# Level 16 to 32 of a blocked triangular inverse on 32-row blocks with compact V and X, the full V laid out by one masked product on GpSimd, and the fourth tile's mean square moved ahead

### Which function is being tuned?

```python
h = rms_norm(x, norm_w[l])                        # mean square of every row, 1024 rows
proj = jnp.einsum('bsd,de->bse', h, w_in[l])
...
# gated_delta_rule, 4 heads of 128 channels, chunks of 64 rows:
a_strict = jnp.where(tri_strict, jnp.einsum('bhnid,bhnjd->bhnij', k_beta, k) * gamma, 0.0)
eye = jnp.eye(CHUNK, dtype=q.dtype)
rhs = jnp.concatenate([v_beta, k_beta * jnp.exp(g)[..., None]], axis=-1)
sol = lax.linalg.triangular_solve(a_strict + eye, rhs, left_side=True, lower=True)
```

### Which lines change?

The first level is done on the four 32-row diagonal blocks of each head. V and X are held compact (`V32`, `X32`: 128 rows x 4 heads x 32) up to 32x32 blocks, so the spreading, both transposes and the update of X work on 128x128 or 128x64 elements. The 8 instructions of 64 columns of each of the two steps become 32 instructions of 16 columns on 32x32 blocks. The mask `um` and its product on GpSimd are gone: the copy of Y on ScalarE is scaled by a column that keeps the odd blocks only. GpSimd lays V out in full (`place_V`) once the 32x32 blocks are there, and ScalarE copies two blocks of X (`place_X`). V and X in full are cleared once. At the start `mean_square(3)` goes ahead of `scale_rows(2)`, and the second half of tile 2 is scaled by ScalarE, as that of tile 3 was. All places of the table are laid anew.

```diff
-            def level_mask(t):
-                pool.wait_ge(u_ready.sem, u_ready.at(t))
-                if t > 0:
-                    pool.wait_ge(y_mm.sem, y_mm.at(t - 1, 1))
-                pool.tensor_tensor(um[:, :, :], U[:, t % U_RING, :, :], masks[:, :].unsqueeze(1).broadcast_to([P, HEADS, P]), ALU.mult)\
-                    .then_inc(um_ready.sem, 1)
+            def place_V(t):
+                pool.wait_ge(v32_ready.sem, v32_ready.at(t))
+                if t == 0:
+                    pool.wait_ge(consts_ready.sem, N_CONSTS + 1)
+                else:
+                    pool.wait_ge(vnew_mm.sem, vnew_mm.at(t - 1))
+                pool.tensor_tensor(V[:, :, :].rearrange("p h (b i) -> p h b i", i=SUB32), V32[:, :, :].unsqueeze(2).broadcast_to([P, HEADS, 4, SUB32]),
+                                   quad_of[:, :].unsqueeze(1).unsqueeze(3).broadcast_to([P, HEADS, 4, SUB32]), ALU.mult).then_inc(v_blocks.sem, 1)
...
+            for t in range(2, 4):
+                act.wait_ge(row_r_ready.sem, row_r_ready.at(t))
+                act.wait_ge((row_sq_act if t == 2 else row_sq_part).sem, 2 if t == 2 else 1)
+                act.activation(x_in[:, t, HALF:DM], x_in[:, t, HALF:DM], ACT.Copy, scale=row_r[:, t:t + 1]).then_inc(x_scaled_act.sem, 1)
...
             def take_Y(t, n):
                 act.wait_ge(y_mm.sem, y_mm.at(t, n))
+                if n == 1:
+                    act.activation(Y[:, 0:HEADS * BLK], PS[:, B_Y, 0:HEADS * BLK], ACT.Copy, scale=even_odd[:, 1:2]).then_inc(y_ready.sem, 1)
+                    return
...
+            def place_X(t):
+
+                act.wait_ge(x_ready.sem, x_ready.at(t, 1))
...
+                for q in range(2):
+                    r = slice(SUB32 * q, SUB32 * (q + 1))
+                    ins = act.activation(X[r, :, r], X32[r, :, :], ACT.Copy)
+                ins.then_inc(placed.sem, 1)
...
             def take_corners(t):
                 act.wait_ge(v_mm.sem, v_mm.at(t, 1))
+                act.wait_ge(v_blocks.sem, v_blocks.at(t))
...
             def level_Y(t):
-                pe.wait_ge(um_ready.sem, um_ready.at(t))
                 pe.wait_ge(x0_ready.sem, x0_ready.at(t))
...
-                each_head(lambda h: pe.matmul(PS[:, B_Y, h * CHUNK:(h + 1) * CHUNK], um[:, h, :], halves(X[:, h:h + 1, :], 4, 0),
-                                              start=True, stop=True), y_mm)
+                for h in range(HEADS):
+                    for q in range(4):
+                        r = slice(SUB32 * q, SUB32 * (q + 1))
+                        mm = pe.matmul(PS[r, B_Y, h * BLK:(h + 1) * BLK], U[r, t % U_RING, h, r], X32[r, h, 0:BLK], start=True, stop=True)
+                mm.then_inc(y_mm.sem, 1)
 
             def level_X(t):
                 pe.wait_ge(y_ready.sem, y_ready.at(t, 1))
-                each_head(lambda h: pe.matmul(PS[:, B_Y, HALF // 2 + h * CHUNK:HALF // 2 + (h + 1) * CHUNK], V[:, h, :], Y[:, h * CHUNK:(h + 1) * CHUNK],
-                                              start=True, stop=True), x_mm)
+                for h in range(HEADS):
+                    for q in range(4):
+                        r, cols = slice(SUB32 * q, SUB32 * (q + 1)), slice(h * BLK, (h + 1) * BLK)
+                        mm = pe.matmul(PS[r, B_Y, HALF // 2 + h * BLK:HALF // 2 + (h + 1) * BLK], V32[r, h, :], Y[r, cols], start=True, stop=True)
+                mm.then_inc(x_mm.sem, 1)
...
-            for t in range(4):
-                if t == 2:
-                    rest_of_squares()
+            for t in range(2):
                 scale_rows(t)
-                if t < 3:
-                    mean_square(t + 1)
+                mean_square(t + 1)
+            rest_of_squares()
+            mean_square(3)
+            scale_rows(2)
+            scale_rows(3)
...
             def update_X(t):
                 dve.wait_ge(x_mm.sem, x_mm.at(t, 1))
-                X_level = halves(X[:, :, :], 4, 0)
-                dve.tensor_tensor(X_level, X_level, blocks(PS[:, B_Y, HALF // 2:HALF], 4), ALU.subtract).then_inc(x_ready.sem, 1)
+                dve.tensor_tensor(X32[:, :, 0:BLK], X32[:, :, 0:BLK], blocks(PS[:, B_Y, HALF // 2:HALF // 2 + HEADS * BLK], 4), ALU.subtract)\
+                    .then_inc(x_ready.sem, 1)
```

More of the change, by code:

```diff
@@ L97 @@
 AT = {
[L98 to L110, removed]
[4 rows of a table removed]
[L115 to L155, removed]
+    "POOL lo": [662, 699],
+    "POOL ab": [923],
+    "POOL clear": [1371],
+    "POOL kp": [2384, 4620, 7493],
+    "POOL Vd": [3931, 4303, 4696, 5487, 6011, 6314, 7426, 7727],
@@ new lines @@
+    "POOL carry": [4354, 4673, 5470, 6366, 7007, 7463],
+    "POOL s": [5527, 5720, 5743, 6129, 7069, 7523, 7568, 7620, 8803],
+    "POOL late_lo": [8597, 8895, 9213, 9269, 9329, 9349, 9421, 9655, 9729, 9865, 9885, 9938, 10003, 10299, 10353, 10407, 10520,
+        10573, 10808, 10910, 11102, 11251, 11307, 11548, 11601, 11681, 11761, 11840],
+    "POOL own_lo": [9057],
+    "POOL o_pow": [9166],
+    "POOL yb_lo": [9672],
+    "POOL a_pow": [10278, 10637, 11005, 11203],
[4 rows of a table added]
+    "ACT channels": [878, 953, 1037, 1073, 2158, 2225, 2250, 2293, 3158, 3188, 3218, 3248, 4440, 4477, 4485, 4547],
@@ new lines @@
+    "ACT ab_w": [914],
+    "ACT tap0": [988, 1108, 1179, 1529, 2199, 2272, 2478, 2585, 3285, 3312, 3534, 3593, 3696, 3777, 4097, 4446, 4450, 4514, 4627,
+        4690],
+    "ACT ab": [1157, 1288],
+    "ACT ab_tok": [1369],
+    "ACT ab_exp": [1491],
+    "ACT tanh": [1506, 1770, 1793, 2031, 2551, 2611, 2875, 3266, 3931, 4151, 4179, 4202, 4225, 4329, 4950, 4952, 5054, 5138, 5217,
+        5371],
+    "ACT cum": [1719],
+    "ACT decays": [1911],
+    "ACT k_sq": [1936, 2054, 2076, 2099, 4114, 4283, 4360, 4510],
@@ new lines @@
+    "ACT kp_rows": [2328, 4565],
+    "ACT kp": [2372, 4612, 5676],
+    "ACT decay": [2431, 2667, 2845, 3019, 4519, 4887, 5170, 6095],
+    "ACT k_tail": [2563, 3627, 4288, 4782, 5417, 5922, 7317],
+    "ACT quads": [2634, 2818, 2978, 3121, 4848, 4994, 6034, 6223],
+    "ACT v_in": [3448, 4172, 4620, 5092, 5652, 6734, 7487, 8406],
+    "ACT qB": [3531, 3549, 3584, 3619],
+    "ACT Yc": [3835, 3925, 4082, 4145, 4281, 4472, 4616, 4685, 4962, 5161, 5285, 5677, 5765, 6025, 6110, 6246, 6732, 6971, 7395,
+        7445, 7505, 7595, 7865, 8394],
@@ new lines @@
+    "ACT Xd": [3910, 4400, 4934, 5493, 5968, 6759, 7423, 7767],
+    "ACT Vc": [3968, 4102, 4383, 4497, 4721, 4982, 5601, 5692, 6071, 6172, 6781, 7091, 7471, 7552, 7911, 8589],
+    "ACT v_new": [4167, 4587, 5233, 5732, 6351, 7277, 7691, 8657],
+    "ACT q_sq": [5047],
+    "ACT s": [5463, 5479, 5498, 5625, 6718, 6772, 6797, 6832, 8126],
+    "ACT s_sq": [5474, 5517, 5531, 5679, 6885, 6894, 7298, 7312, 8371],
+    "ACT z": [5796, 9486],
+    "ACT kT": [5820, 5849, 5874, 6853, 7811, 8002, 8054, 8101, 9295],
@@ new lines @@
+    "ACT v": [7712, 7723, 7758, 7789, 8978, 9056, 9059, 9248],
+    "ACT own_decay": [7838],
+    "ACT late_hi": [8576, 8625, 8678, 8731, 9151, 9176, 9223, 9271, 9318, 9327, 9334, 9342, 9389, 9463, 9652, 9661, 9685, 9811,
+        9861, 9864, 9866, 9869, 9885, 9908, 9971, 9995, 10018, 10089, 10157, 10194, 10331, 10417, 10490, 10513, 10536, 10615,
+        10767, 10800, 10879, 10910, 11071, 11094, 11117, 11179, 11204, 11382, 11517, 11540, 11563, 11586, 11609, 11660, 11683,
+        11706, 11729, 11752],
@@ L156 @@
+    "ACT own_hi": [9052],
+    "ACT o_squares": [9075],
+    "ACT exps": [9414, 9529, 9712, 9762, 10083, 10108, 10354, 10441],
+    "ACT gate": [9649, 9949, 10668, 11048],
+    "ACT yB": [9654],
+    "ACT pT": [9834, 10067, 10572, 10823],
+    "ACT PV": [10088, 10406, 10748, 11147],
+    "ACT o_sq": [10180, 10558, 10866, 11164],
     "ACT upB": [10278, 10308],
-    "ACT yA": [10759, 10948, 11226],
+    "ACT yA": [10759, 10902, 11155],
     "ACT yA_last": [11378],
-    "ACT mT_hi": [11496, 11679],
[18 rows of a table removed]
@@ L178 @@
-    "DVE tap": [1033, 1067, 1101, 1189, 1273, 1307, 1336, 1370, 1424, 1479, 1503, 1805, 2216, 2245, 2272, 2291, 2295, 2299, 2476,
[7 rows of a table removed]
[L186 to L207, removed]
@@ L208 @@
-    "DVE z": [6361, 9525],
-    "DVE decayed_q": [7403],
-    "DVE intra": [7905],
-    "DVE late_lo": [8899, 9028, 9321, 9499, 9585, 9653, 9811, 9814, 9997, 10043, 10073, 10091, 10136, 10332, 10497, 10523, 10710,
-        10806, 10851, 10953, 11075, 11359, 11490, 11569, 11656, 11706, 11815, 11866],
-    "DVE delta_rows": [9125],
-    "DVE max": [9346, 9385, 9656, 9694, 9867, 9931, 10359, 10428],
-    "DVE delta_gated": [9451],
-    "DVE combine": [9610, 9816, 10162, 10602],
-    "DVE lengths": [9759, 10005, 10737, 10994],
@@ L218 @@
-    "DVE a_mean": [10326, 10492, 10989, 11183],
-    "DVE a_rows": [10687, 10698, 11041, 11316],
-    "DVE gate_b": [11328, 11379],
-    "DVE gate_a": [11404, 11460],
-    "DVE merge": [11434, 11516],
+    "ACT mT_hi": [11496, 11638],
[18 rows of a table added]
```

(134 more changed lines are left out.)

### What does the profiler show before the change?

How to read it: one execution, slowest core, us unless ns; L and a number is a source line. 1 busy time by engine, 2 the same in 40 slices (tenths; PEclk the granted TensorE clock), 3 DMA queues, 4 the chain that set the end, 5 groups by cost and what they waited for, 6 DMA issues and landing times.

```text
span 398.7 us, 6673 instructions; the slowest of 8 cores (391.2 to 398.7 us)
## 1 busy us (share of the span) xinstructions
PE 378.1 (95%) x2312; PEld 298.4 (75%) x2312; DVE 287.9 (72%) x702; ACT 231.5 (58%) x540; POOL 106.6 (27%) x99
## 2 busy tenths in 40 slices
PE   0899999979979999999999999999999999999986
PEld 0688578668878786888888787887878847688655
DVE  2694796668988889799896597366643359996395
ACT  2755843566545568576666526433653567987460
POOL 3562000031000120500331420433001375564543
PEclk9999998989999999999999999999999999999999
DMA  7973040813365233224252223212398277757861
GB/s 210 318 179 90 8 104 24 186 53 97 87 131 161 60 76 79 58 76 107 57 132 69 60 60 80 82 26 58 89 239 303 45 246 263 210 188 237 257 217 53
DMA packets 27305, 50.58 MB, mean 127 GB/s; under 512 B 3760, under 2 KB 4232, under 8 KB 27272
## 3 DMA queue, kind: packets, MB, share of 16 engines
q1 hardware_dynamic: 26056, 48.04, 42.4%
q10 hardware_dynamic: 1216, 2.12, 2.2%
HBM read 49.61 MB, written 0.54 MB: 126 GB/s over the span
## 4 chain that ended last, share of the span: by engine, by line
PE 82%; DMA 8%; ACT 4%; DVE 3%; issue 2%; POOL 1%; SPq 0%; ACTq 0%; DVEq 0%
PE PS L1324 8%; PE PS L1326 8%; PE PS L1328 8%; PE PS L1308 6%; PE PS L1306 6%; PE PS L1304 5%; PE PS L1383 5%; DMA w_raw<-in_w_in 3%; PE PS L1373 3%; DMA kv<-in_x 2%; PE PS L1650 2%; PE PS L1575 2%; PE PS L1348 2%; PE PS L1389 2%; PE PS L1597 2%; DMA grow<-g_dram 2%
## 5 line engine op out<-in xcount | busy, mean ns | idle before, releaser
L760 POOL TENSOR_TENSOR w_late_lo<-w_late,w_late_hi 128x512 fp32r<-128x512 f32 x28 | 38.8, 1399 | 55.9 <-ACT w_late_hi L860 55.9
L852 ACT ACTIVATE w_hi<-w_raw 128x512 fp32r<-128x512 f32 x62 | 38.4, 631 | 25.8 <-PE PS L1328 19.5
L1935 DVE TENSOR_TENSOR w_lo<-w_raw,w_hi 128x512 fp32r<-128x512 f32 x56 | 38.2, 685 | 15.2 <-ACT w_hi L852 15.1
L1324 PE MATMUL PS<-w_hi,h_hi 128*128 128x512 f32 x112 | 45.9, 410 | 0.0
L1328 PE MATMUL PS<-w_hi,h_lo 128*128 128x512 f32 x112 | 45.4, 405 | 0.0
L1326 PE MATMUL PS<-w_lo,h_hi 128*128 128x512 f32 x112 | 44.7, 399 | 0.0
L1800 DVE SCALAR_TENSOR_TENSOR kv<-pre,half_conv,kv 128x512 f32<-128x512 f32 x48 | 35.4, 745 | 3.3 <-ACT kv L952 2.9
L860 ACT ACTIVATE w_late_hi<-w_late 128x512 fp32r<-128x512 f32 x56 | 32.2, 625 | 7.1 <-DMA w_late<-in_w_in 3.5
L1941 DVE TENSOR_TENSOR w_late_lo<-w_late,w_late_hi 128x512 fp32r<-128x512 f32 x28 | 27.3, 992 | 8.5 <-ACT w_late_hi L860 8.5
L1308 PE MATMUL PS<-h_hi,w_lo 128*128 128x512 f32 x76 | 32.1, 423 | 0.0
L1304 PE MATMUL PS<-h_hi,w_hi 128*128 128x512 f32 x76 | 31.4, 413 | 0.5 <-ACT pre L943 0.5
(11 more groups left out here) (320 smaller groups left out, 946.8 us busy)
## 6 DMA issues: line engine op xcount, KB each, us to landing
w_raw<-in_w_in SPq DMA_DIRECT2D x92, 256.0 KB, 3.3
w_late<-in_w_in SPq DMA_DIRECT2D x18, 512.0 KB, 5.3
kv<-in_x SPq DMA_DIRECT2D x8, 512.0 KB, 8.6
w_late<-in_w_out SPq DMA_DIRECT2D x8, 512.0 KB, 4.6
grow<-g_dram ACTq DMA_DIRECT2D x8, 256.0 KB, 3.3
w_late<-in_w_up_gdn SPq DMA_DIRECT2D x4, 512.0 KB, 5.8
w_late<-in_w_up_da SPq DMA_DIRECT2D x4, 512.0 KB, 5.4
key_mask<-in_mask SPq DMA_DIRECT2D x1, 512.0 KB, 6.2
```

The source lines that it names most:

```text
L760: pool.tensor_tensor(late_lo(s), place, late_hi(m).bitcast(F32), ALU.subtract).then_inc(late_lo_ready.sem, 1)
L852: act.activation(hi, place, ACT.Copy).then_inc(w_hi_ready.sem, 1)
L1324: pe.matmul(bank, h_hi[:, k, toks], hi, start=k == 0, stop=False)
L1935: dve.tensor_tensor(lo, slab_place(s)[0], hi.bitcast(F32), ALU.subtract).then_inc(w_lo_ready.sem, 1)
```

### What were the times without the change?

| | |
|---|---|
| measured, median of 3 runs | 406.93 us (406.82 to 408.72) |
| profiled execution, own time | 400.43 us |
| its span, slowest core | 398.7 us (cores 391.2 to 398.7) |
| TensorE busy | 378.1 us (95%) |
| VectorE busy | 287.9 us (72%) |
| ScalarE busy | 231.5 us (58%) |
| GpSimd busy | 106.6 us (27%) |
| mean granted TensorE clock of that core | 0.991 |

### Did it help?

Faster: a run takes 1.4% less time than it did.

The kernel after takes 0.9864 of the time of the kernel before, with a 95% interval of 0.9824 to 0.9903: 1.4% less, or 5.5 us of 406.93. The forecast was faster by 2.8 us (0.7%), so the direction held and the gain is about twice the forecast. The plain medians of 15 executions each, 402.43 us after and 402.59 us before, don't show it: nine executions of the kernel after, at a lower granted clock on some cores, and five of the kernel before were slow ones, and the ratio is of the others, 396.4 us after and 401.9 us before in the mean.

A forecast was written before the change was run, and what follows sets the result against it. The prediction took TensorE, busy 95% of the span, to bound the kernel. It took 2.5 us for the level steps and 0.3 us for the head off 406.93 us, giving 404.1 us, with a range of 401.3 to 407.8 us.

The forecast's parts named there:

- the size of the saving per step: First-level steps on TensorE: from 0.89 us to 0.57 to 0.83 us each, saving 1 to 5 us over 16, 2.5 taken.
- The overhead of about 0.3 us: Part of the next level's 0.57 us step on TensorE outside its 0.27 us of starts, kept for the new step.
- The feared other side: GpSimd's layout of about 1.3 us before V's corners delays four of eight tiles 1 us each: about 409.6 us; slower 0.12.
- right that it buys little: VectorE's transposes and spreading, 706 and 690 ns, fall to about a third, which buys little by itself.
- Head: At the start, tile 2 is scaled in 0.48 instead of 0.75 us and tile 3 no longer waits: 0.3 us saved.

The follow-up runs named there:

- The head alone: The kernel before with the fourth tile's mean square moved ahead and the second half of tile 2 scaled by ScalarE: 0.9971 (0.9930 to 1.0012).

### Why the forecast had the right sign and half the size

**Main cause: TensorE sets the pace, and 16 level steps got shorter on it.** One step took 0.90 us of TensorE's stream with 8 full matmuls, and takes 0.58 us with 32 instructions on 32x32 blocks in four quadrants in turn; 16 x 0.32 is 5.1 us, and the part of the kernel that holds the steps fell from 202.4 to 198.1 us. These lengths are of the cores at full clock. With these products alone put into the kernel before, wide VectorE work and old table kept, that part took 198.2 us and the kernel 0.9917 (0.9882 to 0.9953) of the time before. The turn of the quadrants makes it: with the same instructions sorted by quadrant a step took 1.01 us and the kernel 1.0127 of the time before. The Trainium skill says in "TensorEngine Tiling (Array Packing)", Key Properties, that different tiles can execute their weight loads and matmuls in parallel. This case agrees: the starts are 8.4 ns apart in the mean with four quadrants in turn against 22.6 ns sorted by quadrant. The same place says that changing the tiling mode drains the engine. That would fit the 0.32 us of a step of 0.58 us that are not gaps between its starts, but no run here isolates it.

**The step that failed: the size of the saving per step.** The prediction estimated 0.06 to 0.32 us a step and chose about 0.16, 2.5 us over 16 steps. It let the gap between starts lie anywhere from 8 ns (twice the quadrants, half the gap) to 17 ns (no further overlap), and settled in the middle. The runs show the first end, 0.32 us a step and so 5.1 us: 17 ns with two quadrants in turn, 8.4 with four. In both cases one quadrant takes one instruction every 32 ns, the gap that the prediction had read for a single quadrant; divided by four it gives 8 ns. The overhead of about 0.3 us that it took over from the next level's step, 0.57 us with 16 instructions, was right: 32 instructions in four quadrants take just as long as 16 in two.

**What the sum left out: waits that go with the order of events.** The sum had no term for the new table of places. In the kernel before, TensorE waits 1.0 to 1.9 us on every core for the squares of k at about 80 us, and on core 7, at a mean clock of 0.991, 2.2 us more for U. The lists of TensorE's waits have, for the kernel before on core 1 and on core 7 (us in total, times, longest):

```profile
PE PS L1544 <- ACT k_squares L1124: 1.9, 1, 1.9
```

```profile
PE PS L1534 <- DVE U L2058: 2.2, 1, 2.2
```

No core of the kernel after waits for the squares, and for U none waits more than 1.5 us. Up to the 320th big matmul no level step runs, yet the mean of eight cores is 87.2 to 87.8 us in the four profiles with the new table and 88.8 to 92.0 us in the four with the old one. This may be the rest of the gain, as the products alone saved 3.4 us and the whole change 5.5, but the intervals of the two overlap, so it is argued and not shown. Which of the moved places does it was not isolated by a run.

**What was given back.** In the new table ScalarE's first copy of the late weights (place 8576) stands ahead of the last tile's corner of V (place 8589); before it stood behind. ScalarE works in that order, so the corner now waits for a transfer, and TensorE for the corner, 0.8 to 3.5 us on each of the eight cores (2.0 in the mean), where the kernel before has no such wait. Timeline of the kernel after, core 7, then the same matmuls on core 3, and the stretch from 305 to 310 us on core 3 (busy us of PE, PEld, DVE, ACT and POOL, then the granted clock, 0.70, and the DMA share and GB/s):

```profile
293.60 0.63 ACT L860 ACTIVATE w_late_hi<-w_late 128x512 fp32r<-128x512 f32 x1 [4.61 <-DMA w_late<-in_w_in]
294.14 0.36 ACT L1052 ACTIVATE VX<-PS 64x256 f32<-64x256 f32 x1
...
294.55 1.16 PE L1591 MATMUL PS<-r_in,VX 128*128 128x128 f32 x8 [1.15 <-ACT VX L1052]
```

```profile
304.70 2.08 PE L1591 MATMUL PS<-r_in,VX 128*128 128x128 f32 x8 [2.99 <-ACT VX L1052]
```

```profile
305.00:310.00 5.00, 5.00 (x21) 4.31 (x21) 2.38 (x4) 2.95 (x6) 0.73 (x1) 0.70 0.43 134
```

On cores 2, 3 and 6 this wait (2.1 to 3.5 us) was followed by a fall of the granted clock to its lower level, 1.2 GHz: the eight matmuls behind it took 2.08 us on core 3 and 1.16 us on core 7, where the clock stayed at 1.00. TensorE also waits for a copy by ScalarE at 103 to 110 us, up to 2.5 us against 0.7 us before, and on cores 2, 3 and 4 the clock fell behind that too. The level part took 203 to 206 us on cores 2, 3 and 6, against 198.1 us at full clock. With the old head put back, the clock fell behind the wait for the corner on three cores again; in the kernel before no core's clock fell there. Core 1 waited 3.0 us without a fall, and no run took the waits away, so it is argued and not shown that they bring the falls. Over eight cores the level part was 202.6 us before, 201.3 after and 199.3 and 198.9 with the products alone and the old table.

**The feared other side did not come.** The prediction's way to a slower kernel was GpSimd's layout of V, now between the transpose and the corners. It takes 1.17 us a tile, and no wait of TensorE in the kernel after ends with it: the longest new wait, for the last corner, is due to the transfer above.

**VectorE: right that it buys little.** The prediction had its transposes and spreading fall to a third and the time hardly gain by it. They fell from about 700 to 306 and 288 ns, to 0.43 and 0.42 and not to a third, 13 us of VectorE's busy time in all, and on the cores at full clock the level part is the same length with the wide work (198.2 us) as with the compact (198.1 us).

**Head: near in size, but not shown.** The prediction gave 0.3 us for the earlier mean square of the fourth tile. From the half square of that tile to the first projection matmul, 32 cores with the new head took 0.26 us less than 32 with the old one, where single profiles of eight cores differ by as much among themselves. The head alone took 0.9971 (0.9930 to 1.0012) of the time before.

### What carries over to other kernels?

Price a small step on a busy TensorE by what it adds between two big matmuls, and not by its columns; if its blocks are 32x32, order them so that successive matmuls go to different quadrants. When a change comes with a new order of events, look for waits of the critical engine that the old order has outside the changed stage, since they can pay or cost a good part of the change (here up to 2.2 us saved and up to 3.5 us added on a core). And an effect of 0.3 us can't be read from the kernel's time, and even one interval over 64 cores gave only a hint.

### What did the runs show of the hardware that was not expected?

- One quadrant took one instruction on a 32x32 block every 32 ns, however many quadrants took part: 31 or 32 ns from start to start with one, 17 ns in the mean with two in turn, 8.4 ns with four. Sorted by quadrant, the mean was 22.6 ns, as the end of one quadrant overlapped the start of the next.
- The Trainium skill, "TensorEngine Tiling (Array Packing)", Instruction Overhead, gives each matmul an overhead of about 60 cycles, so that one column takes as long as 60; at 2.4 GHz that would be 25 ns as an estimate. One quadrant by itself is somewhat above it, four in turn are three times faster, and the measurement decides.
- 16 or 32 columns made no difference that matters: 0.44 and 0.45 us for 32 instructions in four quadrants.
- The same arithmetic with another nesting of two loops moved a step from 0.58 to 1.01 us, to the wrong side of the 0.90 us that the full-size matmuls took.
